# Two transposes of a gated tile, moved from behind a down product into it: a mixture of experts in fp32r on one core

## The chip, the cores and the metric

The kernel runs on one core of a Trainium2 chip. What counts is the time of one execution on the device in microseconds (us), the median of several runs. The profile is that of one more execution.

The engines of the core are TensorE (PE, matmuls; PEld is its weight load), VectorE (DVE), ScalarE (ACT), GpSimd (POOL) and SyncE (SP, which issues the loads of weights). Each works through its own stream of instructions in order; semaphores tie the streams together.

## The reference

A decoder trunk of two layers for 256 tokens with 1024 features, all in float32. Layer 0 is a gated linear recurrence and a dense SwiGLU with 3584 hidden features. Layer 1 is sliding-window attention and a mixture of 8 experts, each a SwiGLU with 3584 hidden features, of which every token uses two. The experts are what the change touches:

```python
def swiglu(h, w_gate, w_up, w_down):
    return (jax.nn.silu(h @ w_gate) * (h @ w_up)) @ w_down

def moe_swiglu(h, w_router, w_gate, w_up, w_down):
    ...
    for e in range(N_EXPERTS):
        out = out + comb[..., e:e + 1].astype(h.dtype) * swiglu(h, w_gate[e], w_up[e], w_down[e])
    return out
```

## The kernel before

**Staging.** Every expert has room for 96 rows (tokens), which are gathered and held with features on partitions (`xg`). Its weights come in 42 pieces of 1 MB: for each of 14 chunks of 256 hidden features a gate piece, an up piece and a down piece. SP loads them into a ring of 14 slots. To get float32 accuracy from fp32r matmuls each piece is split: ACT casts it to a high part (`split` on ACT, line 673, into `w_hi`), DVE subtracts that from the piece (`split` on DVE, line 1271, into `w_lo`). There are three pairs of such parts, so the split of a piece waits on ACT until PE has used the piece three places before (`parts_used`). Activations are split in the same way.

**Products.** Every product is made of three passes, `PASSES = ((0, 0), (1, 0), (0, 1))`: activations high with weights high, low with high, high with low. The third waits for DVE's low part (`lo_done`). `gate_up` (line 1882) makes the gate product and then the up product of a chunk: 3 passes of 8 matmuls each, which stream 256 columns, into one PSUM bank. ACT puts SiLU on the gate half (line 686), DVE multiplies with the up half (`gate_times_up`, line 1283, semaphore `m_h`). The result `h_tok` has tokens on partitions, so `turn_h` (line 1894) turns it on PE with two transposes of 96 columns, one for each half `f` of the chunk, into PSUM bank 6 or 7 (semaphore `h_turned`, set by the second). ACT stages that as `ht_hi` (line 690) and DVE as `ht_lo` (line 1287, semaphore `ht_ready`). `down` (line 1901) multiplies it with the down piece: 3 passes of 4 matmuls of 512 columns, into banks 2 and 3, which sum over all chunks.

**Order on PE.** It is written out by hand. In `body` a step for chunk c is: gate and up product of chunk c, down product of chunk c-2, in four steps (c 8 to 11) the transposes of rows fetched for the next expert (`turn_rows`, line 1878), in two steps of the last expert the transposes of the residual (`turn_back`, line 1954), and then `turn_h` of chunk c-1. `cross` joins one expert to the next in the same way, with two such steps. `lead` starts the first expert, and `finish` ends the last one: `turn_h` of chunk 13, down product of chunk 12, transposes of the weights of choice (`weights_back`, line 1852), down product of chunk 13.

**Order on ACT and DVE.** In step c ACT does: high parts of gate c and up c, SiLU of chunk c-1, staging of turned chunk c-2, high part of down c-2. DVE does: low parts of gate c and up c, gated product of chunk c-1, staging of turned chunk c-2, low part of down c-2.

Of the kernel before, what the change touches and what calls it, by code (L numbers as in the profile page):

```python
# [37 lines left out]
NCH = F // CHF  # L38
# [81 lines left out]
def trunk(nc, x, positions, params, lru_gates, lru_w_in, lru_w_out, attn_w_qkv, attn_b_qkv, attn_sinks, attn_w_o,  # L120
          ffn_w_gate, ffn_w_up, ffn_w_down, moe_w_gate, moe_w_up, moe_w_down, norm_final, consts, out):
    with ExitStack() as ctx:
# [1363 lines left out]
        def _(pe):  # L1486
# [404 lines left out]
                                                  start=(k == 0 and (a, b) == (0, 0)), stop=(k == KC - 1 and b == 1))  # L1891
                    mm.then_inc(parts_used, 1)

            def turn_h(i, c):
                pe.wait_ge(m_h, NCH * i + (c + 1))
                for f in range(2):
                    mm = nc.tensor.transpose(ps[:, 6 + c % 2, f * CAP:(f + 1) * CAP], h_tok[:, c % 2, f * P:(f + 1) * P],  # L1897
                                             cst[0:CAP, 0:CAP])
                mm.then_inc(h_turned, 1)

            def down(i, c, n, first=False, over=False, halves=False):
                w = [a.rearrange("p (f d) -> p f d", f=2) for a in parts(i, n)]
                pe.wait_ge(ht_ready, NCH * i + (c + 1))
                if c == 0 and over:
# [5 lines left out]
                for a, b in PASSES:  # L1910
                    if b:
                        low_part(i, n)
                    by_half = halves and b
                    for f, g in [(f, g) for g in range(2) for f in range(2)] if by_half else [(f, g) for f in range(2) for g in range(2)]:
                        mm = nc.tensor.matmul(ps[0:CAP, 2 + g, :], hs[a][:, c % 2, f], w[b][:, f, g * 512:(g + 1) * 512],  # L1915
                                              start=(c == 0 and f == 0 and (a, b) == (0, 0)),
                                              stop=(c == NCH - 1 and f == 1 and b == 1))
                        if by_half and (f, g) == (1, 0):
                            mm.then_inc(y_low_done, 1)
                mm.then_inc(parts_used, 1)  # L1920

            def lead(i):
# [5 lines left out]
            def body(i, to_come, first=False, final=False, over=False):  # L1928
                for c in range(2, NCH):
                    n = BODY_AT + 3 * (c - 2)  # L1930
                    gate_up(i, c, n)
                    down(i, c - 2, n + 2, first, over)
                    if c in (8, 9, 10, 11) and to_come:
                        turn_rows(i + 1, c - 8)
                    if final and c in (10, 11):
                        turn_back(c - 10)
                    turn_h(i, c - 1)

            def cross(i):
                pe.wait_ge(xg_ready, 2 * i + 4)  # L1940
                gate_up(i, 0, END_AT)
                down(i, NCH - 2, END_AT + 2)
                turn_h(i, NCH - 1)
                gate_up(i, 1, END_AT + 3)
                down(i, NCH - 1, END_AT + 5)
                turn_h(i + 1, 0)

            def turn_back(b):

# [97 lines left out]
```

## Time and profile before

| | |
|---|---|
| median of 3 runs | 1418.9 us (1418.28 to 1420.02) |
| the profiled execution | 1420.49 us |
| its span, first to last instruction | 1418.7 us |
| PE busy | 1391.4 us |
| DVE busy | 1140.9 us |
| ACT busy | 920.0 us |
| mean granted clock of PE | 0.993 |
| moved by DMA | 438.64 MB, mean 309 GB/s |

The experts take the stretch from about 451 to 1405 us. Busy time is a share of the span and says how full an engine is; whether it matters is for the waits to say. In a timeline every row is a group of instructions of the same kind that follow one another: the time of the first one's start, the time from there to the end of the last, the number. Ends of matmuls are modelled and overlap with the next start, so the pace of PE is read from start to start.

### The profile page before, as it was taken

Reading aid. Unit: us, or ns where it says so; the run is one execution under the profiler, and the core shown is the slowest. Engines: PE = TensorE matmul, PEld = TensorE weight load, DVE = VectorE, ACT = ScalarE, POOL = GpSimd, SP = SyncE. Lnnn points to the kernel's source line nnn. Section 1 sums busy time; section 2 is a strip of 40 time slices with the busy share of each in tenths; the row PEclk is TensorE's granted clock in tenths of the full one; section 3 lists DMA queues with packets and bytes.
Section 4 is the critical chain, followed back from the end, with each engine's and each line's share of the span. In section 5 each row is a group of like instructions: output and inputs, shape, how many; then the busy total and the mean of one; then the engine's idle time right before and its main releaser. Section 6 shows DMA issues by size and latency. Waiting matters only on the chain.

```text
span 1418.7 us, 24784 instructions
## 1 busy us (share of the span) xinstructions
PE 1391.4 (98%) x10390; PEld 1268.5 (89%) x10390; DVE 1140.9 (80%) x1041; ACT 920.0 (65%) x901; POOL 61.1 (4%) x72
## 2 busy tenths in 40 slices
PE   7999999999999999999999999999999999999996
PEld 6899999998888999988899988999888998889994
DVE  6676655558755998888888988888888898888886
ACT  3745444444434877777777777777777777777764
POOL 2030000003001200000000000000000000000030
PEclk9999999999998999999999999999999999999999
DMA  8466765554217999999999999999999999999951
GB/s 343 141 216 231 242 234 185 202 186 145 96 51 302 398 410 402 380 385 369 377 376 402 364 383 393 371 370 389 379 364 373 405 368 377 392 372 371 379 201 47
DMA packets 63582, 438.64 MB, mean 309 GB/s; under 512 B 7550, under 2 KB 7678, under 8 KB 12272
## 3 DMA queue, kind: packets, MB, share of 16 engines
q1 hardware_dynamic: 58752, 422.60, 78.4%
q10 hardware_dynamic: 3568, 10.57, 2.2%
q0 software_dynamic: 1152, 3.88, 0.8%
q8 instruction: 84, 1.38, 0.4%
q14 instruction: 26, 0.21, 0.0%
HBM read 431.44 MB, written 9.04 MB: 310 GB/s over the span
## 4 chain that ended last, share of the span: by engine, by line
PE 96%; DVE 1%; POOL 1%; ACT 1%; issue 0%; DMA 0%; DVEq 0%; POOLq 0%; ACTq 0%
PE ps L1890 43%; PE ps L1915 22%; PE ps L1595 11%; PE ps L1618 5%; PE ps L1509 3%; PE ps L1657 2%; PE ps L1541 2%; PE ps L1760 1%; PE ps L1897 1%; PE ps L1704 1%; PE ps L1524 1%; POOL hn L1445 1%; PE ps L1732 1%; PE ps L1870 0%; POOL hn L1448 0%; PE ps L1499 0%
## 5 line engine op out<-in xcount | busy, mean ns | idle before, releaser
L1271 DVE TENSOR_TENSOR w_lo<-ring,w_hi 128x2048 fp32r<-128x2048 f32 x336 | 767.1, 2291 | 100.8 <-ACT w_hi L673 100.0
L673 ACT CAST w_hi<-ring 128x2048 fp32r<-128x2048 f32 x336 | 641.1, 1911 | 147.1 <-PE ps L1890 147.0
L1890 PE MATMUL ps<-w_hi,xg_hi 128*96 128x256 f32 x1792 | 247.9, 281 | 1.2 <-DVE xg_lo L1277 1.2
L1890 PE MATMUL ps<-w_hi,xg_lo 128*96 128x256 f32 x1792 | 239.8, 276 | 0.0
L1890 PE MATMUL ps<-w_lo,xg_hi 128*96 128x256 f32 x1792 | 239.8, 276 | 0.0
L1890 PEld LDWEIGHTS ps<-w_hi,xg_lo 128*96 128x96 f32 x1792 | 214.0, 161 | 0.0
L1890 PEld LDWEIGHTS ps<-w_lo,xg_hi 128*96 128x96 f32 x1792 | 214.0, 161 | 0.0
L1890 PEld LDWEIGHTS ps<-w_hi,xg_hi 128*96 128x96 f32 x1792 | 212.6, 161 | 1.3 <-DVE xg_lo L1277 1.3
L868 DVE TENSOR_TENSOR w_lo<-ring,w_hi 128x2048 fp32r<-128x2048 f32 x56 | 130.1, 2325 | 73.7 <-ACT w_hi L486 73.7
L486 ACT CAST w_hi<-ring 128x2048 fp32r<-128x2048 f32 x56 | 106.7, 1907 | 98.3 <-PE ps L1595 87.4
L1915 PE MATMUL ps<-w_lo,ht_hi 128*96 128x512 f32 x448 | 124.2, 398 | 0.2 <-DVE w_lo L1271 0.2
L1915 PE MATMUL ps<-w_hi,ht_hi 128*96 128x512 f32 x448 | 122.4, 395 | 2.0 <-ACT w_hi L673 2.0
L1915 PE MATMUL ps<-w_hi,ht_lo 128*96 128x512 f32 x448 | 121.5, 393 | 0.0
L1915 PEld LDWEIGHTS ps<-w_lo,ht_hi 128*96 128x96 f32 x448 | 72.0, 161 | 33.4 <-DVE w_lo L1271 0.7
L1915 PEld LDWEIGHTS ps<-w_hi,ht_lo 128*96 128x96 f32 x448 | 72.2, 161 | 31.4
L690 ACT CAST ht_hi<-ps 128x192 fp32r<-128x192 f32 x112 | 35.7, 319 | 77.8 <-PE ps L1897 77.5
L1915 PEld LDWEIGHTS ps<-w_hi,ht_hi 128*96 128x96 f32 x448 | 67.0, 162 | 17.7 <-ACT w_hi L673 2.2
L1595 PE MATMUL ps<-u_hi,w_hi 128*128 128x256 f32 x448 | 55.8, 277 | 0.0
L1595 PE MATMUL ps<-u_hi,w_lo 128*128 128x256 f32 x448 | 55.5, 276 | 0.0
L1595 PE MATMUL ps<-u_lo,w_hi 128*128 128x256 f32 x448 | 55.5, 276 | 0.0
L1595 PEld LDWEIGHTS ps<-u_hi,w_hi 128*128 128x128 f32 x448 | 53.0, 188 | 0.5 <-issue 0.4
L1595 PEld LDWEIGHTS ps<-u_lo,w_hi 128*128 128x128 f32 x448 | 52.9, 188 | 0.0
(283 smaller groups left out, 1244.2 us busy)
## 6 DMA issues: line engine op xcount, KB each, us to landing
ring<-in_moe_w_gate SPq DMA_DIRECT2D x112, 1024.0 KB, 7.2
ring<-in_moe_w_up SPq DMA_DIRECT2D x112, 1024.0 KB, 7.1
ring<-in_moe_w_down SPq DMA_DIRECT2D x112, 1024.0 KB, 7.4
ring<-in_ffn_w_gate SPq DMA_DIRECT2D x14, 1024.0 KB, 4.9
ring<-in_ffn_w_up SPq DMA_DIRECT2D x14, 1024.0 KB, 5.1
ring<-in_ffn_w_down SPq DMA_DIRECT2D x14, 1024.0 KB, 5.1
ring<-in_lru_w_in SPq DMA_DIRECT2D x7, 1024.0 KB, 12.7
ring<-in_attn_w_qkv SPq DMA_DIRECT2D x6, 1024.0 KB, 4.8
```

The source lines that it names most:

```text
L486: nc.scalar.copy(w_hi[:, j % PARTS], ring[:, slot_at(j)]).then_inc(hi_done, 1)
L673: nc.scalar.copy(w_hi[:, (SPLITS + n) % PARTS], ring[:, s]).then_inc(hi_done, 1)
L690: nc.scalar.copy(ht_hi[:, c % 2], ps[:, 6 + c % 2, 0:2 * CAP].rearrange("p (f n) -> p f n", f=2)).then_inc(ht_hi_ready, 1)
L868: V.tensor_tensor(w_lo[:, j % PARTS], ring[:, slot_at(j)], w_hi[:, j % PARTS].bitcast(F32), ALU.subtract).then_inc(lo_done, 1)
L1271: V.tensor_tensor(w_lo[:, part], ring[:, ORDER_MOE[n % SLOTS]], w_hi[:, part].bitcast(F32), ALU.subtract).then_inc(lo_done, 1)
L1509: mm = nc.tensor.matmul(ps[:, p % 4, f * T:(f + 1) * T], col[:, k, f * P:(f + 1) * P], u_raw[:, k], start=(k == 0), stop=(k == KC - 1))
L1541: mm = nc.tensor.matmul(ps[:, p, f * T:(f + 1) * T], w[b][:, k, f * P:(f + 1) * P], zs[a][:, k], start=False, stop=(k == KC - 1 and b == 1 ...
L1595: mm = nc.tensor.matmul(ps[:, 2 * (c % 2) + f, m * T:(m + 1) * T], w[b][:, k, f * P:(f + 1) * P], us[a][:, k], start=(j > 1 and k == 0 and ...
L1618: mm = nc.tensor.matmul(ps[:, 4 + d // 2, (d % 2) * T:(d % 2 + 1) * T], w[b][:, f, d * P:(d + 1) * P], fs[a][:, c % 2, f], start=False, st ...
L1657: mm = nc.tensor.matmul(ps[:, a % 2, b * T:(b + 1) * T], us[m][:, k, b * P:(b + 1) * P], w[n][:, k], start=False, stop=(k == KC - 1 and m ...
L1890: mm = nc.tensor.matmul(ps[0:CAP, c % 2, m * CHF:(m + 1) * CHF], xs[a][:, k], w[b][:, k], start=(k == 0 and (a, b) == (0, 0)), stop=(k == ...
L1915: mm = nc.tensor.matmul(ps[0:CAP, 2 + g, :], hs[a][:, c % 2, f], w[b][:, f, g * 512:(g + 1) * 512], start=(c == 0 and f == 0 and (a, b) == ...
```

## The change

`turn_h` takes a list of which of its two transposes it is to issue, `down` takes the chunk to be turned, and the calls of `turn_h` behind `down` in `body` and `cross` go. `if turned and not b` holds behind passes (0, 0) and (1, 0), so transpose 0 stands behind the first pass of the down product and transpose 1 behind the second. The wait for `m_h` stands ahead of transpose 0. `lead` and `finish` are as before.

```diff
-            def turn_h(i, c):
-                pe.wait_ge(m_h, NCH * i + (c + 1))
-                for f in range(2):
+            def turn_h(i, c, fs=(0, 1)):
+                if 0 in fs:
+                    pe.wait_ge(m_h, NCH * i + (c + 1))
+                for f in fs:
                     mm = nc.tensor.transpose(ps[:, 6 + c % 2, f * CAP:(f + 1) * CAP], h_tok[:, c % 2, f * P:(f + 1) * P],
                                              cst[0:CAP, 0:CAP])
-                mm.then_inc(h_turned, 1)
-
-            def down(i, c, n, first=False, over=False, halves=False):
+                if 1 in fs:
+                    mm.then_inc(h_turned, 1)
+
+            def down(i, c, n, first=False, over=False, halves=False, turned=None):
...
                         if by_half and (f, g) == (1, 0):
                             mm.then_inc(y_low_done, 1)
+                    if turned and not b:
+                        turn_h(*turned, fs=(a,))
                 mm.then_inc(parts_used, 1)
...
                     gate_up(i, c, n)
-                    down(i, c - 2, n + 2, first, over)
+                    down(i, c - 2, n + 2, first, over, turned=(i, c - 1))
                     if c in (8, 9, 10, 11) and to_come:
                         turn_rows(i + 1, c - 8)
                     if final and c in (10, 11):
                         turn_back(c - 10)
-                    turn_h(i, c - 1)
...
                 gate_up(i, 0, END_AT)
-                down(i, NCH - 2, END_AT + 2)
-                turn_h(i, NCH - 1)
+                down(i, NCH - 2, END_AT + 2, turned=(i, NCH - 1))
                 gate_up(i, 1, END_AT + 3)
-                down(i, NCH - 1, END_AT + 5)
-                turn_h(i + 1, 0)
+                down(i, NCH - 1, END_AT + 5, turned=(i + 1, 0))
```

## Rows read from the trace of the kernel before

**Rows 1.** Page: PE's busy time, and the chain that ended last by line.

```profile
PE 1391.4 (98%) x10390; PEld 1268.5 (89%) x10390; DVE 1140.9 (80%) x1041; ACT 920.0 (65%) x901; POOL 61.1 (4%) x72
...
PE ps L1890 43%; PE ps L1915 22%; PE ps L1595 11%; PE ps L1618 5%; PE ps L1509 3%; PE ps L1657 2%; PE ps L1541 2%; PE ps L1760 1%; PE ps L1897 1%; PE ps L1704 1%; PE ps L1524 1%; POOL hn L1445 1%; PE ps L1732 1%; PE ps L1870 0%; POOL hn L1448 0%; PE ps L1499 0%
```

**Rows 2.** Busy us by stretch: PE, PEld, DVE, ACT, POOL, then clock, DMA share, GB/s.

```profile
690.00:807.00 117.00, 117.00 (x870) 104.96 (x869) 103.58 (x73) 87.76 (x74) 0.00 (x0) 1.00 0.99 381
```

**Rows 3.** Timeline of PE, one steady step: start us, length us, what, count.

```profile
708.37 0.33 PE L1897 MATMUL ps<-cst,hn 96*128 96x96 f32 x2
708.48 1.14 PE L1890 MATMUL ps<-w_hi,xg_hi 128*96 128x256 f32 x8
709.46 1.07 PE L1890 MATMUL ps<-w_hi,xg_lo 128*96 128x256 f32 x8
710.37 1.07 PE L1890 MATMUL ps<-w_lo,xg_hi 128*96 128x256 f32 x8
...
713.99 1.09 PE L1915 MATMUL ps<-w_hi,ht_hi 128*96 128x512 f32 x4
714.92 1.08 PE L1915 MATMUL ps<-w_hi,ht_lo 128*96 128x512 f32 x4
715.85 1.11 PE L1915 MATMUL ps<-w_lo,ht_hi 128*96 128x512 f32 x4
716.79 0.33 PE L1897 MATMUL ps<-cst,hn 96*128 96x96 f32 x2
```

**Rows 4.** Timeline of PE, a step with fetched rows: two pairs together.

```profile
521.70 0.33 PE L1878 MATMUL ps<-cst,row_mem 96*128 96x96 f32 x2
521.87 0.33 PE L1897 MATMUL ps<-cst,hn 96*128 96x96 f32 x2
```

**Rows 5.** Timeline in the finish: transposes of 128 columns ahead of a down product.

```profile
1402.21 0.38 PE L1852 MATMUL ps<-cst,sel_mem 128*96 128x128 f32 x2
1402.32 0.73 PEld L1915 LDWEIGHTS ps<-w_hi,ht_hi 128*96 128x96 f32 x4
...
1403.35 1.10 PE L1915 MATMUL ps<-w_hi,ht_lo 128*96 128x512 f32 x4
```

**Rows 6.** Page, groups: weight loads of 96 and 128 columns, mean ns last.

```profile
L1890 PEld LDWEIGHTS ps<-w_hi,xg_lo 128*96 128x96 f32 x1792 | 214.0, 161 | 0.0
...
L1595 PEld LDWEIGHTS ps<-u_lo,w_hi 128*128 128x128 f32 x448 | 52.9, 188 | 0.0
```

**Rows 7.** Line 1897's weight loads: ns min/median/max, first and last start.

```profile
L1897 PEld LDWEIGHTS ps<-cst,hn x224: 138/141/143, 462.3 to 1396.5; 96*128 96x128 f32 x112
```

**Rows 8.** Timeline of DVE and ACT in the same step; in brackets idle before.

```profile
710.14 0.42 DVE L1283 TENSOR_TENSOR hn<-ps,hn 96x256 f32<-96x256 f32 x1
...
717.16 0.32 ACT L690 CAST ht_hi<-ps 128x192 fp32r<-128x192 f32 x1 [0.73 <-PE ps L1897]
717.38 1.91 ACT L673 CAST w_hi<-ring 128x2048 fp32r<-128x2048 f32 x1
```

**Rows 9.** Timeline in the finish: ACT's staging and cast, and PE's wait.

```profile
1396.70 0.32 ACT L690 CAST ht_hi<-ps 128x192 fp32r<-128x192 f32 x1 [2.58 <-PE ps L1897]
1396.91 1.90 ACT L673 CAST w_hi<-ring 128x2048 fp32r<-128x2048 f32 x1
...
1398.86 1.17 PE L1915 MATMUL ps<-w_hi,ht_hi 128*96 128x512 f32 x4 [2.04 <-ACT w_hi L673]
```

**Rows 10.** Timeline of PE, the last step of the last expert.

```profile
1387.75 0.33 PE L1897 MATMUL ps<-cst,hn 96*128 96x96 f32 x2
1387.86 1.16 PE L1890 MATMUL ps<-w_hi,xg_hi 128*96 128x256 f32 x8
1388.87 1.10 PE L1890 MATMUL ps<-w_hi,xg_lo 128*96 128x256 f32 x8
...
1395.40 1.09 PE L1915 MATMUL ps<-w_lo,ht_hi 128*96 128x512 f32 x4
1396.33 0.49 PE L1897 MATMUL ps<-cst,hn 96*128 96x96 f32 x4
```

## The prediction

> **What bounds the kernel now.** I read the page first: the share of busy time by engine, and the chain that ended last. The reader is to see that TensorE (PE) is busy 98% of the span and that the chain lies on it, 43% of the span on line 1890 (gate and up products) and 22% on line 1915 (down products) [rows 1]. The second view is the table by stretches of time: over 117 us in the experts PE shows no idle time at all and a granted clock of 1.00, which is 2.4 GHz, while VectorE (DVE) is busy 104 us and ScalarE (ACT) 88 us [rows 2]. So time changes only if PE's own stream gets shorter or longer, or if a wait appears in it. The third view is PE's timeline over one step of the expert loop, from one pair of transposes to the next: 708.37 to 716.79, 8.42 us, made of six gate/up passes of 8 matmuls, three down passes of 4 matmuls, and the pair [rows 3]. The fourth is the same for the end of the last expert, where PE does wait.
>
> **What the change does to the stream.** It removes and adds no instruction. Of the 112 pairs of transposes on line 1897, 12 in each of 8 bodies and 2 in each of 7 crossings are moved, 12 x 8 + 2 x 7 = 110. The first one of the first expert and the last one of the last stay. In a moved pair the first transpose now stands between passes 1 and 2 of the down product, the second between passes 2 and 3, and the next gate product (in four steps of an expert the transposes of fetched rows, line 1878) stands directly behind pass 3. No DMA is issued by it, and none of SP's or POOL's instructions is passed; `turn_rows` and `turn_back` stay behind the down product.
>
> **Price of the transposes where they stand now.** Pair to gate product is 0.11 us, and the first gate pass behind it takes 0.98 where the next takes 0.91, so a pair with its junction costs 0.11 + 0.98 - 0.91 = 0.18 us [rows 3]. A pair that is followed by other transposes instead takes 521.70 to 521.87, 0.17 us [rows 4], so one transpose is 0.085 us. The 0.01 us between 0.18 and 0.17 is an excess of the junction: the gate matmuls directly behind a pair run a little slower than the later ones of the step.
>
> **Price where they will stand.** No row shows a transpose of 96 columns between down passes. The nearest row is the one in the finish, where two transposes of 128 columns (line 1852) are followed by a down pass: the first starts at 1402.21, the second 0.11 later (at 1402.32, where the load for the matmul behind it is issued), and from 1402.21 to the start of the second down pass at 1403.35 is 1.14 us [rows 5]. Less two transposes of 0.11 that leaves 0.92 for the pass, as in a steady step (0.93, [rows 3]). So a down product behind a transpose starts without a bubble and runs as usual. By this row a moved pair costs 2 x 0.085 = 0.17 us and the excess of 0.01 us behind it goes. Bounds: the whole excess of 0.01 to 0.02 us (rounding of the rows) goes, -2.2 us over 110 pairs; or the excess follows each of the two transposes instead of one pair, 2 x 0.01 - 0.01 = +0.01, +1.1 us. I take 0.01 us saved for each pair, 110 x 0.01 = **-1.1 us**, since the row in the finish is the only one with this order.
>
> The clear point is what is *not* saved. A transpose occupies the array for 0.085 us wherever it stands; putting it between 512-column matmuls hides nothing of that, because PE has no idle time for it to fill.
>
> Here a rule speaks for another result. Weight loads for the products are listed with 161 ns for 96 columns and 188 ns for 128 [rows 6], those of the transposes, of 128 columns, with 141 [rows 7]. The Trainium skill, page "TensorE: Matmul & The Clock Gate", section "Part 2: What happens when you issue a matmul", says that the next tile's weights load while this tile's matmul runs, and that a load takes its columns divided by 1.2 GHz, so about 107 ns for 128 columns and 80 ns for 96. By that rule the second transpose, with its load of 128 columns, would be held up behind a 96-column transpose now and not behind a down matmul later, and a pair would go from 187 to 160 ns; an estimate by that page is -3.0 us in all. The rows speak against it: a pair followed by transposes, all with 128-column loads, takes 0.17 us and not 0.21 [rows 4], the listed load is shorter than that of 96 columns and not longer [rows 6, 7], and transposes of 128 moving columns with 96-column loads take more, 0.11 [rows 5]. So what is streamed sets the pace and not what is loaded.
>
> **The wait.** The wait for the gated tile (m_h) is moved forward, ahead of pass 2 of the down product. DVE writes that tile at 710.14 to 710.56 (line 1283) for the pair that now stands at 716.79 [rows 8]. The new place is behind pass 1, at 714.92 [rows 3], so over 4 us remain. On DVE the gated product of chunk c-1 stands ahead of the staging of chunk c-2 that this very down product waits for, so it can never be the later of the two. Queued behind the wait on PE are passes 2 and 3; they lose nothing.
>
> **ACT and what follows it.** ACT now sits idle 0.73 us until the second transpose, stages the transposed tile from 717.16 and starts the cast of the next down weights at 717.38 [rows 8]. After the change the second transpose ends before 716.3, so the staging needn't wait for it, and the cast waits for the end of the down product: pass 3 ends at 715.85 + 1.11 = 716.96 now [rows 3] and 0.17 later then, 717.13, and ACT sees an end on PE some 0.04 later (the transposes end at 716.79 + 0.33 = 717.12, the staging starts at 717.16), 717.17. What is late next is thus the down product itself, and ACT gains only 0.2 us of the 0.73. DVE, then SP's next load, move forward by at most that. All of this runs beside PE, which has no idle time in the stretch [rows 2], so it is costed at nothing; if the cover were thin, an earlier ACT would only thicken it. The DMA share of 0.99 at 381 GB/s [rows 2] says that the loads have little to spare, but PE could only notice if its step shrank by much more than the 0.01 us of the forecast.
>
> **The end.** There PE does wait: 2.04 us for the cast of the down weights of chunk 12, which ACT starts at 1396.91 behind the staging at 1396.70 [rows 9]. That staging will be done before, and the cast starts when down product 11 ends: 1395.40 + 1.09 = 1396.49 now [rows 10], 0.17 later then, and 0.04 until ACT sees it, 1396.70. The gain of **-0.2 us** goes through to the end, as DVE's low part follows that cast.
>
> **Sum.** -1.1 - 0.2 = -1.3 us. The profiled execution took 1420.49 us for a span of 1418.7; it would be 1419.2. The median of the three runs is 1418.9 and lies 1.6 below the profiled one; the same difference gives **1417.6 us**.
>
> **Rivals.**
> - *The pair gets cheaper than its 0.17 us.* For it: the weight loads of the two lengths differ by 188 - 161 = 27 ns [rows 6], and a load of 128 columns is taken from behind a short instruction, which gives 110 x 0.027 = 3.0 us, and with 0.2 at the end 1418.9 - 3.2 = 1415.7 us. If the third down pass, 0.94 against 0.93 for the second [rows 3], also loses its excess of 0.01 (0.02 with rounding) because no transpose stands behind it, up to another 2.2 us, 1413.5. Against it: [rows 4, 5, 7] as said, and in the last expert pass 3 takes 0.93 without excess though the transposes stand in the same place [rows 10]. Chance 0.20 that it comes out below 1416.1.
> - *PE falls into its slower cadence.* In the last steps of the last expert a step takes 1387.75 to 1396.33, 8.58 us, instead of 8.42 [rows 3, 10]. Its first gate pass takes 1.01 instead of 0.98, and the next five with the first two down passes take 1388.87 to 1395.40, 6.53, instead of 709.46 to 715.85, 6.39, so it is a cadence of the whole step and it is there from the first matmuls behind a pair. I can't name what does. Its price is 0.16 us a step; from 1.3/0.16 = 8 more slow steps it eats the gain, from (1.3 + 2.8)/0.16 = 26 more the kernel is slower by over 0.2%, and with some 105 of the 110 steps it is 1417.6 + 16.8 = 1434 us. For it: the junction is exactly what the change touches. Against it: the excess stands behind transposes, and those no longer stand ahead of the gate product. Chance 0.13.
> - *Two turns cost more than one.* Going from down matmul to transpose and back happens twice instead of once in a step. The excess behind each could be as large as that behind a slow pair, 0.11 + 1.01 - 0.93 - 0.17 = 0.02 us, or 0.03 with rounding [rows 10], and 2 x 0.03 - 0.01 = +0.05 a step is 5.5 us, 1424 us with the 0.2 at the end. Chance 0.15, half of it inside 0.2%.
> - *The change does nothing on PE* because the junction costs the same everywhere: 1418.7. This is within the forecast's range.
>
> **How the numbers follow.** 0.2% of this time, about what a measurement can tell from no change, is 2.8 us: below 1416.1 is faster, above 1421.7 slower. Forecast case (1416.1 to 1419.9) 0.52, of both signs but all within 0.2%; cheaper pair 0.20, all faster; slow cadence 0.13, all slower; two turns 0.15, half each within and above. Faster 0.20, same 0.52 + 0.07 = 0.59, slower 0.13 + 0.08 = 0.21. The range takes in the cheaper pair with its 3.0 us and part of the lost excess, down to 1414.3, and two turns up to 1422.5; left out are most of the slow cadence (0.13) and the ends of the others (0.07).
>
> **What the profile after would show.** Single transposes of line 1897 between down passes, pass to pass 0.93 + 0.085 where 0.93 stands now, the third down pass directly followed by the gate product, and that first gate pass at 0.91 instead of 0.98. ACT's idle time of 0.73 us ahead of the staging gone, and about 0.5 of it back ahead of the cast of the down weights. The forecast is wrong if the step is not 8.40 to 8.43 us: under 8.39 a transpose was hidden or the excess was larger than I read; 8.45 to 8.50 means a junction cost in the down product, 8.58 the slow cadence.

## The result, and the profile after

The changed kernel took 1428.95 us (median of 4 runs, 1427.54 to 1429.80) against 1419.46 us before (4 runs, 1418.28 to 1420.22). The ratio measured is 1.0061, 95% interval 1.0049 to 1.0072; that of the two medians is 1.0067. It is 9.5 us slower by the medians; 1417.6 was forecast, with a range up to 1422.5. The profiled executions differ by 8.4 us (1428.85 against 1420.49) and their spans by 8.2 (1426.9 against 1418.7).

The page of the changed kernel, to be read against [rows 1] (busy time by engine, the chain by line):

```profile
PE 1400.9 (98%) x10390; PEld 1278.2 (90%) x10390; DVE 1141.6 (80%) x1041; ACT 917.4 (64%) x901; POOL 62.9 (4%) x72
...
PE ps L1890 44%; PE ps L1917 22%; PE ps L1595 11%; PE ps L1618 5%; PE ps L1509 3%; PE ps L1657 2%; PE ps L1541 2%; PE ps L1760 1%; PE ps L1898 1%; PE ps L1704 1%; PE ps L1524 1%; POOL hn L1445 1%; PE ps L1732 1%; PE ps L1870 0%; DMA ring<-in_lru_w_in 0%; POOL hn L1448 0%
```

The instructions are the same in number, the chain is the same, and PE is busy 9.5 us longer. No new wait explains it: over the same 117 us PE again shows no idle time and the clock is 1.00, as in [rows 2]:

```profile
690.00:807.00 117.00, 117.00 (x853) 104.64 (x852) 102.25 (x71) 86.48 (x73) 0.00 (x0) 1.00 0.99 378
```

It only has 853 matmuls in it instead of 870. So each matmul takes longer on the average, and the timeline of one step (the changed kernel, PE, start to start) shows which, against [rows 3]:

```profile
715.80 1.09 PE L1917 MATMUL ps<-w_hi,ht_hi 128*96 128x512 f32 x4
716.73 0.25 PE L1898 MATMUL ps<-cst,hn 96*128 96x96 f32 x1
716.75 1.15 PE L1917 MATMUL ps<-w_hi,ht_lo 128*96 128x512 f32 x4
717.74 0.25 PE L1898 MATMUL ps<-cst,hn 96*128 96x96 f32 x1
717.77 1.14 PE L1917 MATMUL ps<-w_lo,ht_hi 128*96 128x512 f32 x4
718.75 1.10 PE L1890 MATMUL ps<-w_hi,xg_hi 128*96 128x256 f32 x8
719.68 1.09 PE L1890 MATMUL ps<-w_hi,xg_lo 128*96 128x256 f32 x8
...
724.35 0.40 PE L1917 MATMUL ps<-w_hi,ht_hi 128*96 128x512 f32 x1
```

The down product with both transposes in it takes 715.80 to 718.75, 2.95 us. In [rows 3] down product and pair take 713.99 to 716.79 and 0.11 more, 2.91, and 0.07 of the first gate pass (0.98 - 0.91) belongs to them, 2.98. That part is no dearer than forecast, even 0.03 cheaper. But the six gate and up passes behind it take 718.75 to 724.35, 5.60 us, 0.93 each, where they took 0.91. That is the slower cadence of [rows 10], now in the middle of the kernel. A plain step is 715.80 to 724.35, 8.55 us instead of 8.42.

It is not in every step. Where the transposes of fetched rows stand behind the down product, most steps keep 0.91, but one of four doesn't (here the gate product behind the third such group is slow, 0.93 from its second pass to its third, and the one behind the fourth is not, 0.90):

```profile
778.62 0.33 PE L1878 MATMUL ps<-cst,row_mem 96*128 96x96 f32 x2
778.74 1.16 PE L1890 MATMUL ps<-w_hi,xg_hi 128*96 128x256 f32 x8
779.73 1.10 PE L1890 MATMUL ps<-w_hi,xg_lo 128*96 128x256 f32 x8
780.66 1.09 PE L1890 MATMUL ps<-w_lo,xg_hi 128*96 128x256 f32 x8
...
787.35 0.33 PE L1878 MATMUL ps<-cst,row_mem 96*128 96x96 f32 x2
787.46 1.14 PE L1890 MATMUL ps<-w_hi,xg_hi 128*96 128x256 f32 x8
788.44 1.07 PE L1890 MATMUL ps<-w_hi,xg_lo 128*96 128x256 f32 x8
789.34 1.07 PE L1890 MATMUL ps<-w_lo,xg_hi 128*96 128x256 f32 x8
```

A step is called slow below when the second and third pass of its gate product take over 1.84 us together (1.87 against 1.81). Of the 111 gate products in the experts that open a step, 5 are slow before and 86 after. From the first of them to the last the timeline goes from 936.43 to 946.47 us, +10.0; 81 more slow ones at about 0.13 are 10.5. The stretch behind the last one went from 30.8 to 29.8, -1.0 (the end, below), the one ahead of the first from 451.43 to 450.65, -0.8, where the change does nothing. Together +8.2, the whole difference of the spans.

The +10.0 can be split by summing the starts over all steps: the gate and up passes from the second of each step on take 10.8 us more, the first gate passes 2.8 less, the down products with all transposes 2.0 more. So the junction that the forecast was about did save 0.8 us, and the pace of the other passes cost 10.8. The question is what makes a step slow.

### The profile page after: what moved, and what is told of

Its sections match the earlier page's. It is cut to its first block, busy times and chain, and to the rows that moved or that the text cites. A ratio compares the mean times of both kernels' runs of the same rounds, so it can differ in the third digit from the quotient of the medians.

```text
span 1426.9 us, 24784 instructions
## 1 busy us (share of the span) xinstructions
PE 1400.9 (98%) x10390; PEld 1278.2 (90%) x10390; DVE 1141.6 (80%) x1041; ACT 917.4 (64%) x901; POOL 62.9 (4%) x72
## 4 chain that ended last, share of the span: by engine, by line
PE 96%; DVE 1%; POOL 1%; ACT 1%; DMA 0%; issue 0%; SPq 0%; DVEq 0%; POOLq 0%; ACTq 0%
PE ps L1890 44%; PE ps L1917 22%; PE ps L1595 11%; PE ps L1618 5%; PE ps L1509 3%; PE ps L1657 2%; PE ps L1541 2%; PE ps L1760 1%; PE ps L1898 1%; PE ps L1704 1%; PE ps L1524 1%; POOL hn L1445 1%; PE ps L1732 1%; PE ps L1870 0%; DMA ring<-in_lru_w_in 0%; POOL hn L1448 0%
## 5 line engine op out<-in xcount | busy, mean ns | idle before, releaser
L1890 PE MATMUL ps<-w_lo,xg_hi 128*96 128x256 f32 x1792 | 244.1, 278 | 0.0
L1890 PE MATMUL ps<-w_hi,xg_lo 128*96 128x256 f32 x1792 | 244.1, 278 | 0.0
L1890 PEld LDWEIGHTS ps<-w_hi,xg_hi 128*96 128x96 f32 x1792 | 221.8, 162 | 12.0 <-DVE xg_lo L1277 1.3
L1890 PEld LDWEIGHTS ps<-w_lo,xg_hi 128*96 128x96 f32 x1792 | 218.0, 161 | 0.0
L1890 PEld LDWEIGHTS ps<-w_hi,xg_lo 128*96 128x96 f32 x1792 | 218.0, 161 | 0.0
L1917 PE MATMUL ps<-w_hi,ht_lo 128*96 128x512 f32 x448 | 127.8, 407 | 0.0
L1917 PE MATMUL ps<-w_lo,ht_hi 128*96 128x512 f32 x448 | 127.5, 406 | 0.2 <-DVE w_lo L1271 0.2
L1917 PEld LDWEIGHTS ps<-w_lo,ht_hi 128*96 128x96 f32 x448 | 64.0, 162 | 26.5 <-DVE w_lo L1271 0.7
L1917 PEld LDWEIGHTS ps<-w_hi,ht_lo 128*96 128x96 f32 x448 | 64.1, 162 | 26.1
L1898 PE MATMUL ps<-cst,hn 96*128 96x96 f32 x224 | 54.9, 247 | 0.0
```

The costliest lines, as they stand in the source:

```text
L1890: mm = nc.tensor.matmul(ps[0:CAP, c % 2, m * CHF:(m + 1) * CHF], xs[a][:, k], w[b][:, k], start=(k == 0 and (a, b) == (0, 0)), stop=(k == ...
```

## The experiments

The time of each is one execution beside the kernel before on the same chip, unless more runs are named, so small differences of these times say little; the counts of slow steps are read from the traces. Theories are told by letters, each explained where it is first expected.

### Is it the split of the pair, or what stands ahead of the gate product?

The kernel before took 1418.72 us beside the four kernels of this section. `one_behind` puts the second transpose back behind the down product, in `body` and in the same way at both places of `cross`.

```diff
-                    if turned and not b:
-                        turn_h(*turned, fs=(a,))
+                    if turned and (a, b) == (0, 0):
+                        turn_h(*turned, fs=(0,))
...
+                    turn_h(i, c - 1, fs=(1,))
...
```

> The first transpose stands behind pass 1 of the down product as in the changed kernel, the second stands behind the whole down product again, directly ahead of the gate product. Theory J (what stands directly ahead of the gate product sets its cadence: transposes there give 0.91 us a pass, a down matmul there gives 0.93): gate passes at 0.91, a step of 8.40 to 8.43 us instead of 8.55, time 1416 to 1420. Theory L (PE's instruction stream runs too far ahead of the array when nothing short stands between down and gate): one short instruction is hardly enough, gate passes stay at 0.93, 1427 to 1430. Theory S (splitting the pair is what costs, at two places inside the down product): step as in the changed kernel or a little less, 1425 to 1429.

1419.53 us, span 1417.6, 3 slow steps. One steady step of it:

```profile
698.90 0.25 PE L1898 MATMUL ps<-cst,hn 96*128 96x96 f32 x1
698.93 1.14 PE L1890 MATMUL ps<-w_hi,xg_hi 128*96 128x256 f32 x8
699.91 1.07 PE L1890 MATMUL ps<-w_hi,xg_lo 128*96 128x256 f32 x8
700.82 1.07 PE L1890 MATMUL ps<-w_lo,xg_hi 128*96 128x256 f32 x8
...
707.33 0.25 PE L1898 MATMUL ps<-cst,hn 96*128 96x96 f32 x1
```

Transpose to transpose 8.43 us, passes at 0.91. Half of the change is still in it, so the transpose between passes 1 and 2 costs nothing more than itself, and the loss is gone with the slow cadence. Theory J had this time; theories L and S had 1425 or more.

`pair_in` has both transposes behind pass 2 inside the down product.

```diff
-                    if turned and not b:
-                        turn_h(*turned, fs=(a,))
+                    if turned and (a, b) == (1, 0):
+                        turn_h(*turned)
```

> Both transposes together behind pass 2 of the down product, so one turn instead of two inside it, and the gate product directly behind the down product. Theory J and theory L: gate passes at 0.93 as in the changed kernel, a step of 8.53 to 8.57, time 1427 to 1430. Theory S: 8.42 to 8.45, time 1418 to 1421.

1435.06 us, span 1433.2, 109 slow steps: slower than either theory said, because now the steps with fetched rows are slow too, though transposes stand directly ahead of their gate products. That counts against theory J already, and theory S, which had 1418 to 1421, falls.

`self_wait` ties PE's sequencer to the array ahead of each gate product.

```diff
+                if turned:
+                    pe.wait_ge(h_turned, NCH * turned[0] + (turned[1] + 1))
```

> The changed kernel with one more wait of PE ahead of the gate product, for the second transpose's own semaphore, which is set by PE itself at the start of pass 3. The array has four 512-column matmuls (0.93 us) left then, so it doesn't run dry, but PE's sequencer can't be further ahead of the array than that at this point. Theory L: gate passes go to 0.91, a step of 8.40 to 8.45, 1414 to 1420. Theory J and theory S: no difference to the changed kernel, 8.55, 1427 to 1430.

1430.28 us, 86 slow steps, the same steps as in the changed kernel, and the same 946.5 us from the first gate product to the last. Theory L falls as far as this tests it: holding the sequencer to four matmuls ahead at this point changes nothing. A shorter lead was not tried.

`extra_pair` adds two transposes that nobody uses behind the down product of the changed kernel.

```diff
+                if turned:
+                    k = turned[1]
+                    for f in range(2):
+                        nc.tensor.transpose(ps[:, 6 + (k + 1) % 2, (2 + f) * CAP:(3 + f) * CAP], h_tok[:, k % 2, f * P:(f + 1) * P],
+                                            cst[0:CAP, 0:CAP])
```

> The changed kernel with two more transposes of the same tile, into an unused part of a bank, behind the down product and so directly ahead of the gate product (work that nobody uses). They cost 0.17 us a step by themselves. Theory J: gate passes at 0.91, which gives back 0.13 or more, a step of 8.57 to 8.60, time 1429 to 1434. Theory L: also faster if the pair is enough. Theory S (and every theory in which the place inside the down product is what costs): 8.55 + 0.17 = 8.72, time 1446 to 1449.

1443.82 us, span 1442.0, between the theories, and the timeline says why: steps alternate.

```profile
714.62 0.33 PE L1928 MATMUL ps<-cst,hn 96*128 96x96 f32 x2
714.74 1.14 PE L1890 MATMUL ps<-w_hi,xg_hi 128*96 128x256 f32 x8
715.71 1.07 PE L1890 MATMUL ps<-w_hi,xg_lo 128*96 128x256 f32 x8
716.62 1.07 PE L1890 MATMUL ps<-w_lo,xg_hi 128*96 128x256 f32 x8
...
723.21 0.33 PE L1928 MATMUL ps<-cst,hn 96*128 96x96 f32 x2
723.33 1.16 PE L1890 MATMUL ps<-w_hi,xg_hi 128*96 128x256 f32 x8
724.33 1.10 PE L1890 MATMUL ps<-w_hi,xg_lo 128*96 128x256 f32 x8
725.27 0.40 PE L1890 MATMUL ps<-w_lo,xg_hi 128*96 128x256 f32 x2
```

The same instructions in the same order, 0.91 a pass in one step and 0.93 to 0.94 in the next: 57 of 111 are slow.

### Is it ACT and DVE, or PE by itself?

The kernel before took 1420.39 us beside the four kernels of this section. `light_before` and `light_after` split only 64 of 2048 columns of each piece in the experts, so the experts' sums are not the reference's.

```diff
-                nc.scalar.copy(w_hi[:, (SPLITS + n) % PARTS], ring[:, s]).then_inc(hi_done, 1)
+                nc.scalar.copy(w_hi[:, (SPLITS + n) % PARTS, 0:64], ring[:, s, 0:64]).then_inc(hi_done, 1)
...
-                V.tensor_tensor(w_lo[:, part], ring[:, ORDER_MOE[n % SLOTS]], w_hi[:, part].bitcast(F32),
+                V.tensor_tensor(w_lo[:, part, 0:64], ring[:, ORDER_MOE[n % SLOTS], 0:64], w_hi[:, part, 0:64].bitcast(F32),
```

> The kernel before, but in the experts ACT and DVE split only the first 64 of the 2048 columns of each piece (the rest of both parts keeps old values, so the experts' sums are not the reference's). PE's stream is the same instruction for instruction, with little traffic of ACT and DVE beside it. Theory C (the slower matmuls are those that meet ACT's and DVE's reads and writes): no slow matmuls left anywhere, neither behind the pair nor in the third down pass nor in the slow steps at both ends, a step of 8.36 to 8.39 and the slow ones gone. Theory P (the cadence comes from PE's own sequence of instructions): 8.42 and the slow steps of 8.58 where they were.

> The same cut of ACT's and DVE's splits in the changed kernel. Theory C: gate passes go from 0.93 to 0.91, a step of 8.38 to 8.42. Theory P: 0.93 and 8.55 as in the changed kernel.

1419.13 us with 5 slow steps, and 1427.84 us with 86. `light_after` by stretch:

```profile
690.00:807.00 117.00, 117.00 (x853) 104.64 (x852) 20.80 (x71) 20.05 (x73) 0.00 (x0) 1.00 0.99 374
```

DVE's busy time falls from 102 to 21 us, ACT's from 86 to 20, and PE makes the same 853 matmuls in the stretch. Theory C falls entirely: both kernels keep their time and their count of slow steps, as theory P had it. What else could act on PE from outside is the DMA traffic, which no run varies (share 0.99 in the stretch of the changed kernel). Its trace weighs against that too: its last gate product, at 1397.12, is as slow as the others, with a DMA share of only 0.23 from 1396 to 1402 us.

`no_turns` leaves the moved transposes out (and so stages old tiles, and its output is not the reference's).

```diff
-                    if turned and not b:
-                        turn_h(*turned, fs=(a,))
+                    if turned and not b and a == 0:
+                        pe.wait_ge(m_h, NCH * turned[0] + (turned[1] + 1))
+                    if turned and not b and a == 1:
+                        mm.then_inc(h_turned, 1)
```

> The changed kernel without the moved transposes: the wait for the gated tile stays ahead of pass 2, the semaphore is set by the last matmul of pass 2, and what ACT and DVE stage is old (so the output is not the reference's). It shows PE's cadence with nothing but products. If the slow cadence is what products alone settle into and transposes kick PE out of it: gate passes 0.93, a step of 8.55 - 0.17 = 8.37 to 8.39, time near 1410. If the transposes inside the down product are what brings it about: gate passes 0.91, a step of 8.21 to 8.25, time 1392 to 1397.

1406.28 us, span 1404.4, 52 slow steps, alternating for long stretches like `extra_pair`: products alone fall into either cadence.

```profile
712.28 1.08 PE L1890 MATMUL ps<-w_hi,xg_hi 128*96 128x256 f32 x8
713.21 1.07 PE L1890 MATMUL ps<-w_hi,xg_lo 128*96 128x256 f32 x8
714.11 1.07 PE L1890 MATMUL ps<-w_lo,xg_hi 128*96 128x256 f32 x8
...
719.59 1.10 PE L1917 MATMUL ps<-w_lo,ht_hi 128*96 128x512 f32 x4
720.53 1.11 PE L1890 MATMUL ps<-w_hi,xg_hi 128*96 128x256 f32 x8
721.48 1.10 PE L1890 MATMUL ps<-w_hi,xg_lo 128*96 128x256 f32 x8
722.41 0.28 PE L1890 MATMUL ps<-w_lo,xg_hi 128*96 128x256 f32 x1
```

It also gives the price of the transposes inside the down product. From the first gate product to the last it takes 925.0 us, 21.4 less than the changed kernel; 34 fewer slow steps at about 0.13 are 4.4, which leaves 17.0 for 220 transposes, 0.077 each. Slow plain steps alone take 8.56 us with the two transposes and 8.41 without, 0.146 for the two. So hardly anything of them is hidden, about 0.01 us of the 0.085 each at most.

`wide_after` loads 128 stationary columns for gate and up products (the last of the eight tiles gets a wrong part of the operand, so its output is not the reference's).

```diff
-                    xs = (xg_hi, xg_lo)
+                    xs = [a[:, :, :].rearrange("p k n -> p (k n)") for a in (xg_hi, xg_lo)]
...
-                            mm = nc.tensor.matmul(ps[0:CAP, c % 2, m * CHF:(m + 1) * CHF], xs[a][:, k], w[b][:, k],
+                            mm = nc.tensor.matmul(ps[:, c % 2, m * CHF:(m + 1) * CHF], xs[a][:, min(CAP * k, KC * CAP - P):min(CAP * k, KC * CAP - P) + P], w[b][:, k],
```

> The changed kernel with the stationary operand of gate and up products widened from 96 to 128 columns (the 32 more are the next tile's, their rows of the product are not used; for the eighth tile the 128 columns begin 32 earlier, so its part of the sum is wrong). In the dense layer, with 128-column loads, every pass has the same pace, 0.113 us a matmul. Theory W (two cadences exist only with the shorter load): all gate passes at 0.91, a step of 8.39 to 8.43, time 1412 to 1417. Theory C and theory P as far as it is a matter of order alone: 0.93 and 8.55. If a longer load costs by itself, over 0.93.

1439.06 us, span 1437.1: the gate passes behind the first take 0.95 in 89 slow steps and 0.91 in the 22 others. Two cadences exist with the longer load too, and the slow one is slower. Theory W falls.

### What picks the cadence?

The kernel before took 1420.78 us beside the next four (median of 15 runs). `one_behind_timed` is `one_behind` again, in 11 runs.

> The kernel with the first transpose behind pass 1 and the second behind the down product again, timed in five rounds. Its steps took 8.42 us, 8.58 with fetched rows, and the two slow steps at the start of the first expert were left. By its span, 1417.6 against 1418.7, it should be level with the kernel before: ratio 0.999 to 1.001. If the changed kernel's loss were due to anything else than the cadence of the gate and up products (the split pair, ACT's earlier staging), it would be slower by over 0.2%.

1420.22 us, ratio 1.000, 0.9991 to 1.0009. As expected. Its trace has 3 slow steps, the same three as the first one of `one_behind`.

`t0_pass2` differs from it in one place: the first transpose stands behind pass 2.

```diff
-                    if turned and (a, b) == (0, 0):
+                    if turned and (a, b) == (1, 0):
                         turn_h(*turned, fs=(0,))
```

> As one_behind, but the first transpose behind pass 2 instead of pass 1 of the down product. Theory J (a transpose directly ahead of the gate product is what gives its fast cadence): fast gate passes of 0.91, step 8.42, time 1417 to 1420. Theory F (the cadence is one of two that PE's stream can lock into, and the exact spacing of the starts ahead of the gate product picks it; an order that looks as good can fall into the other): may be either, in all steps or in every other one; slow in all of them is 8.56, 1430 to 1436.

1428.44 us, 61 slow steps, in groups of two fast and two slow or so. What stands directly ahead of the gate product is the same as in `one_behind`; theory J falls.

`pair_ahead` has the pair ahead of the down product, and a plain matmul ahead of the gate product.

```diff
-                    if turned and not b:
-                        turn_h(*turned, fs=(a,))
...
+                if turned:
+                    turn_h(*turned)
                 hs = (ht_hi, ht_lo)
```

> Both transposes ahead of the down product instead of behind it, so the gate product follows a plain down product. Theory J: slow gate passes (0.93) in all steps, 2.80 for the down product, 0.18 for the pair and 5.60: 8.56 to 8.58, 1430 to 1434. Theory F: as in the kernel without turns, fast and slow may alternate, a mean step of 8.48 to 8.52, 1422 to 1428; it is not fixed by what stands directly ahead.

1421.88 us, span 1420.0, 32 slow steps: mostly fast with no transpose ahead. The second gate pass takes 0.93 us in the step that begins at 718.42 and 0.90 in the one at 726.99, behind the same instructions.

`short_extra` adds one transpose of 32 rows ahead of the gate product of the changed kernel.

```diff
+                if turned:
+                    k = turned[1]
+                    nc.tensor.transpose(ps[:, 6 + (k + 1) % 2, 2 * CAP:2 * CAP + 32], h_tok[0:32, k % 2, 0:P], cst[0:32, 0:32])
```

> The changed kernel with one short transpose more directly ahead of the gate product (32 rows of the tile, into an unused part of a bank, work that nobody uses). It costs about 0.08 by itself. Theory J: fast, 8.55 + 0.08 - 0.14 = 8.49 to 8.51, 1420 to 1425. Theory F: either, or alternating: all slow is 8.63 to 8.65, 1436 to 1440, alternating 1428 to 1432.

1459.98 us, more than any theory allowed, with only 24 slow steps. The short transpose itself is what costs:

```profile
699.84 1.14 PE L1917 MATMUL ps<-w_lo,ht_hi 128*96 128x512 f32 x4
700.91 0.24 PE L1927 MATMUL ps<-cst,hn 32*128 32x32 f32 x1
701.09 1.16 PE L1890 MATMUL ps<-w_hi,xg_hi 128*96 128x256 f32 x8
```

From the third down pass to the gate product it is 1.25 us where the changed kernel has 0.98, so a transpose of 32 rows and 32 moving columns costs 0.27 us and not 0.08. As a test of the cadence it says only that the steps behind it are mostly fast.

The last group (kernel before: 1420.24 us, median of 15 runs) changes one size. `filler64` puts an ordinary fp32r product of 64 moving columns ahead of the gate product of the changed kernel, `filler128` and `filler192` one of 128 and 192.

```diff
+                if turned:
+                    k = turned[1]
+                    nc.tensor.matmul(ps[0:CAP, 6 + (k + 1) % 2, 2 * CAP:2 * CAP + 64], hs[0][:, c % 2, 0], ht_hi[:, c % 2].rearrange("p f n -> p (f n)")[:, 0:64],
+                                     start=True, stop=True)
```

> The changed kernel with one more small product directly ahead of the gate product: fp32r like the products around it, 96 stationary columns, 64 moving columns out of the staged tile, into an unused part of a bank (nobody uses it). It should cost about 0.08 by itself, the time of the weight load of the gate matmul behind it. Theory K (a transpose, or a change between fp32 and fp32r, is needed to get the fast cadence): slow gate passes in all plain steps, 8.63 to 8.65, 1436 to 1438. Theory F (only the spacing of the starts ahead of the gate product picks the cadence): fast in many or all steps although no transpose stands there, 8.49 to 8.51 where fast; which steps it can't say.

> The same with 128 moving columns, one size changed. It costs about the same 0.08. Theory K: slow in all plain steps. Theory F: the count of slow steps differs from that of the 64-column one if a few ns of spacing matter, is the same if the load of the next weights hides the difference.

> The same with 192 moving columns; what it streams (192 of 256 columns of a 0.113 us gate matmul, about 0.085) now passes the load behind it. Theory K: slow in all plain steps, 8.64 to 8.66. Theory F: as before, its own count of slow steps.

1436.47 us with 84 slow steps, 1441.24 with 105, and 1425.18 with 4. The one of 64 and the one of 192 columns:

```profile
702.80 0.19 PE L1927 MATMUL ps<-ht_hi 128*96 128x64 f32 x1
702.83 1.15 PE L1890 MATMUL ps<-w_hi,xg_hi 128*96 128x256 f32 x8
703.82 1.10 PE L1890 MATMUL ps<-w_hi,xg_lo 128*96 128x256 f32 x8
704.75 1.09 PE L1890 MATMUL ps<-w_lo,xg_hi 128*96 128x256 f32 x8
```

```profile
700.76 0.25 PE L1927 MATMUL ps<-ht_hi 128*96 128x192 f32 x1
700.85 1.07 PE L1890 MATMUL ps<-w_hi,xg_hi 128*96 128x256 f32 x8
701.76 1.07 PE L1890 MATMUL ps<-w_hi,xg_lo 128*96 128x256 f32 x8
```

More work makes the kernel faster: with 192 columns instead of 128, 16 us less. No transpose and no fp32 is needed for the fast cadence, so theory K falls, and theory F is what is left: the stream locks into one of two cadences, and a few hundredths of a microsecond in the spacing ahead of the gate product decide which (here the filler starts 0.03 or 0.09 us ahead of the gate product). Of this, the two cadences are shown, and that order and size ahead of the gate product select them. That the spacing does it is argued and not shown: theory F allowed either outcome in every run, and none varied the spacing alone. Which spacing gives which is not explained by any of these runs.

What selects it is not chance from one execution to the next. The changed kernel, `self_wait` and `light_after` have exactly the same 86 slow steps, and in the changed kernel the pattern of 14 steps is the same in each expert from the second to the seventh.

### The end

`tail_inside` is `one_behind` with the changed kernel's order in the very last step alone. Its edits against `one_behind`:

```diff
-                    if turned and (a, b) == (0, 0):
-                        turn_h(*turned, fs=(0,))
+                    if turned and not b and (a == 0 or both):
+                        turn_h(*turned, fs=(a,))
...
-                    down(i, c - 2, n + 2, first, over, turned=(i, c - 1))
+                    down(i, c - 2, n + 2, first, over, turned=(i, c - 1), both=(final and c == NCH - 1))
...
-                    turn_h(i, c - 1, fs=(1,))
+                    if not (final and c == NCH - 1):
+                        turn_h(i, c - 1, fs=(1,))
```

> The order of one_behind in every step but the last one of the last expert, where both transposes stand inside the down product as in the changed kernel. In the changed kernel the stretch from the last step's down product to the next down product was 4.39 us against 5.32 before, since ACT's staging and cast wait for the second transpose there and for nothing else. If that is a gain of its own: 0.9 us less than one_behind, a span near 1416, ratio to the kernel before 0.9985 to 0.9995. If it is given back by the waits behind it: ratio 0.9995 to 1.0005.

1417.65 us (11 runs) against 1420.24: ratio 0.9984, 0.9975 to 0.9993, span 1415.4. It is faster than both kernels, by 2.6 us than the kernel before. Its finish, against [rows 9]:

```profile
1393.44 0.32 ACT L690 CAST ht_hi<-ps 128x192 fp32r<-128x192 f32 x1 [1.65 <-PE ps L1898]
...
1395.61 1.17 PE L1917 MATMUL ps<-w_hi,ht_hi 128*96 128x512 f32 x4 [1.11 <-ACT w_hi L673]
```

PE's wait is 1.11 us instead of 2.04. Of the gain over the kernel before, the profiled executions have 1.3 us between the first gate product and the last (935.2 against 936.4) and 1.1 behind that (29.7 against 30.8).

Against `one_behind` the stretch behind the last gate product is 2.0 us shorter (29.7 against 31.7), and the shorter wait is only 0.9 of that. The other 1.1 is the clock: in both traces of `one_behind` the granted clock falls to its lower level, 1.2 GHz, behind PE's wait of 2.04 us, and down product 12 with its waits takes 1395.97 to 1400.40, 4.43 us, against 3.34 in `tail_inside` (1395.61 to 1398.95), where the clock stays at 1.00. The stretch in `one_behind_timed`, with the clock third from the end:

```profile
1396.00:1399.00 3.00, 3.00 (x9) 1.95 (x10) 3.00 (x3) 1.94 (x2) 0.00 (x0) 0.61 0.00 0
```

The kernel before has the same wait of 2.04 us and keeps 1.00 in its profiled execution, so the wait by itself doesn't decide it.

`pair_ahead` has a still better end. With the pair ahead of down product 11 the staging and the cast run beside that product, and PE doesn't wait for the cast at all:

```profile
1397.61 1.15 PE L1919 MATMUL ps<-w_hi,ht_hi 128*96 128x512 f32 x4
...
1400.58 1.14 PE L1919 MATMUL ps<-w_hi,ht_hi 128*96 128x512 f32 x4
```

From down product 11 to down product 12 it is 2.97 us, and the stretch behind the last gate product is 27.9 us. `one_behind` with this order in the last step was not run.

### All of them beside one another

| kernel | ahead of a plain step's gate product | slow of 111 | span, us |
|---|---|---|---|
| before | down product, two transposes | 5 | 1418.7 |
| changed | down product with transposes behind passes 1 and 2 | 86 | 1426.9 |
| one_behind, one_behind_timed | transpose behind pass 1, one behind the product | 3, 3 | 1417.6, 1416.9 |
| t0_pass2 | transpose behind pass 2, one behind the product | 61 | 1426.6 |
| pair_in | both behind pass 2 | 109 | 1433.2 |
| pair_ahead | pair, then the down product | 32 | 1420.0 |
| no_turns | down product | 52 | 1404.4 |
| extra_pair | changed, two transposes | 57 | 1442.0 |
| filler64, 128, 192 | changed, a product of so many columns | 84, 105, 4 | 1434.6, 1439.3, 1423.3 |
| short_extra | changed, a transpose of 32 rows | 24 | 1458.2 |
| self_wait, light_after | changed | 86, 86 | 1428.5, 1425.9 |
| wide_after | changed, gate and up products with 128 stationary columns | 89 | 1437.1 |
| light_before | as before | 5 | 1417.2 |
| tail_inside | as one_behind | 2 | 1415.4 |

## Why the prediction was wrong

- **What bounds the kernel: right.** PE's stream alone does; ACT and DVE with a fifth of their work beside it change nothing (`light_before`, `light_after`).
- **The price of a transpose inside the down product: right within 0.01 us.** 0.17 us a pair was forecast and nothing hidden. Three down passes of 0.93 and two transposes of 0.085 make 2.96, and the changed kernel's step has 2.95; `no_turns` gives 0.07 to 0.08 a transpose.
- **The excess of the junction: right in sign.** 2.95 against 2.98 us for down product and pair in a slow plain step; 0.01 saved was forecast, 0.03 measured. Over all steps the first gate passes and the down products together saved 0.8 us, where 1.1 was forecast.
- **The cheaper pair, as a rival: its size came, its cause is open.** It had 0.027 us less for a pair, and 0.03 less was measured. In slow plain steps, against the 8.41 us of `no_turns`, the split pair of the changed kernel costs 0.146 us and the pair that stands together in `pair_in` 0.165 (8.57 us a step). The Trainium skill, page "TensorE: Matmul & The Clock Gate", section "Part 2: What happens when you issue a matmul", is the source of the rule on weight loads by which the prediction estimated 0.160 us for the split pair. The measured 0.146 lies nearer to that than to the forecast's 0.17, so the prediction dismissed it too firmly; no run changes the loads of the transposes alone. At 0.03 a step it could not offset the slower passes.
- **The gate and up passes: this is the step that failed.** The sum held all of them at 0.91 us, also the first ("that first gate pass at 0.91 instead of 0.98"), and put a change of their pace at nothing, because transposes would no longer stand ahead of them. They went to 0.93 in 81 more steps: 10.8 us more in the passes from the second on. The slower cadence was named as a rival with 0.16 us a step and a chance of 0.13, and its measured price is 0.13 for a plain step (0.16 for six slower passes less the 0.03 above); but the argument against it, that the excess stands behind transposes and these go away, took the direction for granted. [rows 10] showed equal instructions behind equal transposes at two cadences, and that should have been read as: what picks the cadence is not known, so any new order may land in either. In the other kernels of this document the slow steps are 2 to 109 of 111. What the runs show in place of the forecast's step is a pace of the gate and up passes that depends on the order and size of what stands ahead of them. What sets it inside PE stays open.
- **Two turns cost more than one: wrong as a rival.** `one_behind` has two turns and loses nothing, `pair_in` has one and is the slowest of these orders.
- **The wait for the gated tile: right.** No idle time of PE ends on it.
- **ACT: right in the steady steps.** Its wait for the second transpose is gone there, and it waits for the end of the down product instead, 0.57 us in the changed kernel's last such step:

```profile
1397.37 1.91 ACT L673 CAST w_hi<-ring 128x2048 fp32r<-128x2048 f32 x1 [0.57 <-PE ps L1917]
```

- **The end: mis-sized, 0.2 us forecast and 0.9 measured.** I took it that the cast of down 12 waits for down product 11, as in the other steps. In the finish there is no gate or up piece between these, and the piece three places before down 12 is gate 13, long used. So the cast waits for the staging alone, and that came earlier by the whole way of the second transpose. In the changed kernel, against [rows 9]:

```profile
1404.95 0.32 ACT L690 CAST ht_hi<-ps 128x192 fp32r<-128x192 f32 x1 [1.64 <-PE ps L1898]
1405.16 1.90 ACT L673 CAST w_hi<-ring 128x2048 fp32r<-128x2048 f32 x1
...
1407.12 1.17 PE L1917 MATMUL ps<-w_hi,ht_hi 128*96 128x512 f32 x4 [1.13 <-ACT w_hi L673]
```

From the start of down product 11 to that of down product 12 it is 1402.73 to 1407.12, 4.39 us, against 1393.54 to 1398.86, 5.32, before: 0.93 less. `tail_inside` shows that this is kept to the end of the kernel.

## What to carry to other kernels

Where PE is busy from end to end, a reordering must be judged start to start, pass by pass, and not by the sum of its instructions: moving 220 of 10390 matmuls changed the pace of most gate and up matmuls. If a trace shows the same instructions at two paces with the clock and the neighbours equal, take the slower one as a possible outcome of any change ahead of them, and try several orders that are equal on paper; here their spans go from 1416.9 to 1433.2 us. When a producer's step moves forward, look up in each place which wait comes next for its consumer; the one place where no other wait came next (the finish) held the gain of this change that lasted, and the order that moved the producer furthest forward (`pair_ahead`) the largest one.

## What the runs showed of the hardware

- Matmuls of 256 columns behind one another run at 0.113 or at 0.117 us each (passes of eight at 0.907 and 0.933), at the same granted clock of 1.00, for whole steps, with the same count of slow steps when ACT and DVE do almost nothing. The Trainium skill, page "TensorE: Matmul & The Clock Gate", section "Back-to-back issue gap", gives for isolated matmuls a gap of columns divided by 2.4 GHz plus 2.5 ns, by which 0.109 us is an estimate for 256 columns, and says that in a stream with weight loads both operations set the spacing. The rows show neither 0.109 us nor one value.
- With stationary operands of 128 columns instead of 96 the slow pace is 0.95 a pass, the fast one stays at 0.91 (`wide_after`).
- A wait of PE for the semaphore of its own second transpose, which starts 1.0 us ahead of the gate product, costs nothing and leaves the cadence as it is (`self_wait`: 946.5 us from the first gate product to the last and 86 slow steps, both as without it).
- A transpose of 96 rows and 96 moving columns between matmuls of 128 rows costs 0.07 to 0.09 us (`no_turns`, [rows 4]), one of 32 rows and 32 moving columns 0.27 us (`short_extra`). Why is open.
- Behind the same wait of 2.04 us of PE the granted clock fell to 1.2 GHz for a time in both traces of `one_behind` (mean 0.61 from 1396 to 1399 us in `one_behind_timed`) and stayed at 1.00 in that of the kernel before.
- What the two cadences are inside PE is open. Shown is only that order and sizes ahead of the gate product select them, that load on ACT and DVE and the added wait do not, and that a transpose directly ahead is neither needed for the fast one (`filler192`) nor enough for it (`pair_in`, `t0_pass2`).
